# Three changes to one encoder-layer kernel: x in column chunks behind unread matmuls, latent heads mixed with output-projection tiles, differential heads mixed with pieces

**Trace summary.** How to read it: one execution, slowest core, us unless ns; L and a number is a source line. 1 busy time by engine, 2 the same in 40 slices (tenths; PEclk the granted TensorE clock), 3 DMA queues, 4 the chain that set the end, 5 groups by cost and what they waited for, 6 DMA issues and landing times.

```text
span 2472.3 us, 36686 instructions
## 1 busy us (share of the span) xinstructions
PE 2416.7 (98%) x16259; PEld 2376.2 (96%) x16259; DVE 1187.2 (48%) x895; ACT 802.5 (32%) x690; POOL 139.6 (6%) x61
## 2 busy tenths in 40 slices
PE   7999999999999999999999989999999999999998
PEld 5999999999999999989899779999999999999998
DVE  6444444444444447455584237444444444444445
ACT  3322322232223224343433334322322332223223
POOL 2000000000000001000000001000000000000001
PEclk9999999999999999999999899999999999999999
DMA  5444444444444444525243114444444444444441
GB/s 195 154 148 143 150 153 152 143 146 152 153 147 144 150 153 149 169 79 184 70 148 126 51 47 141 151 142 150 153 153 145 145 152 153 150 143 149 153 153 60
DMA packets 178896, 345.98 MB, mean 140 GB/s; under 512 B 10383, under 2 KB 17046, under 8 KB 178518
## 3 DMA queue, kind: packets, MB, share of 16 engines
q1 hardware_dynamic: 175942, 337.11, 40.9%
q0 software_dynamic: 2160, 7.60, 0.9%
q10 hardware_dynamic: 736, 0.41, 0.1%
HBM read 339.45 MB, written 5.65 MB: 140 GB/s over the span
## 4 chain that ended last, share of the span: by engine, by line
PE 94%; DVE 4%; ACT 1%; DMA 0%; issue 0%; SPq 0%; DVEq 0%; ACTq 0%
PE ps L1222 30%; PE ps L1224 30%; PE ps L1223 30%; DVE mov_lo L835 2%; DVE w_lo L818 1%; ACT work L636 0%; PE ps L1298 0%; DMA work<-in_x_sample 0%; PE ps L1602 0%; PE ps L1617 0%; PE ps L1258 0%; PE ps L1614 0%; PE ps L1578 0%; PE ps L1451 0%; PE ps L1586 0%
## 5 line engine op out<-in xcount | busy, mean ns | idle before, releaser
L1222 PE MATMUL ps<-mov_hi,w_hi 128*128 128x320 f32 x3568 | 1107.2, 310 | 9.6 <-DVE w_lo L818 8.5
L1223 PE MATMUL ps<-mov_lo,w_hi 128*128 128x320 f32 x3568 | 1103.4, 309 | 0.0
L1224 PE MATMUL ps<-mov_hi,w_lo 128*128 128x320 f32 x3568 | 1103.3, 309 | 0.0
L818 DVE TENSOR_TENSOR w_lo<-raw,w_hi 128x2048 fp32r<-128x2048 f32 x313 | 717.4, 2292 | 744.9 <-ACT w_hi L505 744.8
L505 ACT CAST w_hi<-raw 128x2048 fp32r<-128x2048 f32 x313 | 596.7, 1906 | 1425.7 <-PE ps L1224 1425.6
L1222 PEld LDWEIGHTS ps<-mov_hi,w_hi 128*128 128x128 f32 x3568 | 670.6, 188 | 12.8 <-issue 10.2
L1223 PEld LDWEIGHTS ps<-mov_lo,w_hi 128*128 128x128 f32 x3568 | 670.7, 188 | 0.5
L1224 PEld LDWEIGHTS ps<-mov_hi,w_lo 128*128 128x128 f32 x3568 | 670.6, 188 | 0.0
L1222 PE MATMUL ps<-h_hi,w_hi 128*128 128x320 f32 x1488 | 462.4, 311 | 4.7 <-DVE h_lo L907 4.7
L1223 PE MATMUL ps<-h_lo,w_hi 128*128 128x320 f32 x1488 | 462.1, 311 | 0.0
L1224 PE MATMUL ps<-h_hi,w_lo 128*128 128x320 f32 x1488 | 462.0, 310 | 0.0
(11 more groups left out here) (199 smaller groups left out, 787.8 us busy)
## 6 DMA issues: line engine op xcount, KB each, us to landing
raw<-in_ffn_w_gate SPq DMA_DIRECT2D x88, 1024.0 KB, 5.0
raw<-in_ffn_w_up SPq DMA_DIRECT2D x88, 1024.0 KB, 5.0
raw<-in_ffn_w_down SPq DMA_DIRECT2D x88, 1024.0 KB, 5.0
raw<-in_w_in SPq DMA_DIRECT2D x28, 1024.0 KB, 5.2
raw<-in_w_out SPq DMA_DIRECT2D x16, 1024.0 KB, 5.1
raw<-in_mla_w_uq SPq DMA_DIRECT2D x12, 256.0 KB, 4.0
raw<-in_w_in SPq DMA_DIRECT2D x4, 640.0 KB, 4.0
work<-in_x_prompt SPq DMA_DIRECT2D x2, 1024.0 KB, 6.5
```

What stands on the lines that cost most here:

```text
L818: dve.tensor_tensor(w_lo[:, n % SPLIT_SLOTS, :], raw[:, n % RAW_SLOTS, :], w_hi[:, n % SPLIT_SLOTS, :].bitcast(F32), ALU.subtract).then_in ...
L1222: pe.matmul(out, w[0], x[0], start=first, stop=False)
L1223: pe.matmul(out, w[0], x[1], start=False, stop=False)
L1224: return pe.matmul(out, w[1], x[0], start=False, stop=last)
```

**Timings so far.**

- median of 3 runs: 2474.5 us (2468.34 to 2477.76)
- the profiled execution: 2474.09 us
- its span in the profile: 2472.3 us
- mean granted TensorE clock: 0.994
- PE, DVE, ACT, POOL busy: 98%, 48%, 32%, 6%
- HBM read: 339.45 MB

**Task.**

```
x += 0.5 * SwiGLU_1(RMSNorm(x))            # width 5632
h  = RMSNorm(x); z = h @ w_in              # q | k | v | c_q | c_kv | k_rope, 3904 columns
A  = differential attention(q, k, v)       # 8 heads: softmax1 - lam * softmax2, ALiBi, chunk mask
B  = latent attention(c_q, c_kv, k_rope)   # 8 heads, w_uq and w_ukv expand the latents
x += concat(A, B) @ w_out                  # 2048 x 2048
x += 0.5 * SwiGLU_2(RMSNorm(x))
y  = RMSNorm(x)
```

**Patch.**

**x in column chunks, unread matmuls first.** x is loaded in four column chunks of 512 (all three row blocks each), and behind the first chunk the first weight unit in four quarters. The gains are issued by ACT, the lambda vectors by POOL. PE begins with ten 128 x 128 fp32 matmuls of `ones` whose result nobody reads. Unit 0 runs k block by k block as the tiles and quarters get ready, ACT and DVE read the turned x from PSUM, and the chunks 1 to 3 are turned in the middle of units 0 to 2. The first norm's sums come from ACT in token layout (`sum_x`); three small products in the middle of unit 3 spread the scale factors (`spread_rstd`), instead of `add_up`.

```
+            def x_load(q):
+                cols = slice(UC * q, UC * q + UC)
+                for t, (r0, rows) in enumerate(TOK):
+                    src = x_prompt[0, r0:r0 + rows, cols] if t < 2 else x_sample[0, :, cols]
+                    sp.dma_start(wk(X_TOK + t * D + UC * q, UC, slice(0, rows)), src).then_inc(x_in[q], 16)
...
+            def first_from_x():
+                def first_ready(k):
+                    pe.wait_ge(x_lo, k + 1)
+                    pe.wait_ge(first_lo if k < UK - 1 else lo_done, k + 1 if k < UK - 1 else 1)
+                unit(0, 0, 0, 0, mov(0), True, False, tile_ready=first_ready, between={8: lambda: turn_x(1)})
+                for q in range(1, 4):
+                    pe.wait_ge(x_lo, 4 * q + 4)
+                    unit(q, 0, 0, 0, mov(q), False, q == 3,
+                         between={8: lambda q=q: turn_x(q + 1)} if q < 3 else {8: spread_rstd})
...
+            pe.wait_ge(ones_set, 1)
+            for _ in range(10):
+                pe.matmul(ps[:, 7, 0:P], ones[:, :], ones[:, :], start=True, stop=True)
             pe.wait_ge(id_in, 16)
-            for t in range(3):
-                pe.wait_ge(x_in[t], 16)
-            turn_x(0)
             pe.wait_ge(gains_in, 16 * 7)
             pe.wait_ge(lam_in, 16 * 4)
...
+            turn_x(0)
             pe.wait_ge(gains_set, 2)
```

```
                 for h in range(h0, h0 + HB):
-                    if h == h0 + HB - 1:
-                        pe.wait_ge(biased, h + 1)
-                        z_unit(3 * hf + 3, 0)
                     da_transpose(h)
                     if h + 2 < h0 + HB:
                         da_scores(h + 2)
+                    z_tile(3 * hf + 3, 0, 4 * (h - h0), 4 * (h - h0) + 4)
                     da_values(h)
+                pe.wait_ge(biased, h0 + HB)
```

```
+                c0 = HEADS + 2 * hb
+                value_job(0)
+                pe.wait_ge(job_drained, jk + 8)
+                mla_scores(c0)
+                for t in range(1, 7):
+                    value_job(t)
+                mla_scores(c0 + 1)
+                pe.wait_ge(job_drained, jk + 15)
+                mla_transpose(c0)
+                fill(0)
+                mla_values(c0)
+                fill(1)
+                fill(2)
+                mla_transpose(c0 + 1)
+                fill(3)
+                mla_values(c0 + 1)
...
+            for j in range(8):
+                if j == 1:
+                    pe.wait_ge(o_lo_done, 6)
+                out_unit(U_OB + j, GR_OB + j, 2 + j // 4, frees=(j == 0))
```

More of the change, by code:

```diff
@@ L173, in build @@
         cc_in = sem("cc_in")
+        first_hi = sem("first_hi")
+        first_lo = sem("first_lo")
         hi_done = sem("hi_done")
@@ L252, in x_bank @@
         def x_bank(j):
-            return j if j < 4 else 4 + j % 4
+            return 4 + j % 4
         def y_bank(n):
@@ new lines, in copy_x, with x_tiles_lo, x_norm @@
+            def copy_x(j):
+                dve.tensor_copy(xT[:, j, :], ps[:, x_bank(j), 0:T]).then_inc(x_copied, 1)
+            def x_tiles_lo(q):
+                for j in range(4 * q, 4 * q + 4):
+                    x_tile_lo(j)
+                    copy_x(j)
+            def x_norm():
+                dve.wait_ge(x_sums, 3)
+                dve.tensor_scalar(xs[:, 0:3], xs[:, 0:3], 1.0 / D, EPS, ALU.mult, ALU.add).then_inc(x_mean, 1)
+                dve.wait_ge(x_root, 1)
+                y, a, v = xs[:, 3:6], xs[:, 6:9], xs[:, 0:3]
+                link(dve.reciprocal(y, y))
+                link(dve.tensor_tensor(a, y, y, ALU.mult))
+                link(dve.tensor_tensor(a, a, v, ALU.mult))
+                link(dve.tensor_scalar(a, a, -0.5, 1.5, ALU.mult, ALU.add))
+                link(dve.tensor_tensor(a, a, y, ALU.mult))
+                dve.wait_ge(ones_set, 1)
+                for t, (r0, rows) in enumerate(TOK):
+                    last = dve.tensor_scalar(wk(F_ACC + P * t, P, slice(0, rows)), ones[0:rows, :],
+                                             xs[0:rows, 6 + t:7 + t], None, ALU.mult)
+                last.then_inc(x_rstd, 1)
@@ L947, in _ @@
+            for j in range(4):
+                copy_x(j)
             ffn(0, 0, 0)
@@ L1224, in triple, with unit @@
                 return pe.matmul(out, w[1], x[0], start=False, stop=last)
-            def unit(n, i, g, gi, moving, first, last, tiles=4, tile_ready=None, frees=False):
-                pe.wait_ge(lo_done, n + 1 + 12 * i)
+            def unit(n, i, g, gi, moving, first, last, tiles=4, tile_ready=None, frees=False, between=None):
+                if n:
+                    pe.wait_ge(lo_done, n + 1 + 12 * i)
                 if first and g >= 2:
@@ L1237, in unit @@
                          [(m, k) for k in range(UK) for m in range(tiles)])
-                for m, k in order:
+                for at, (m, k) in enumerate(order):
                     if tile_ready is not None and m == 0:
                         tile_ready(k)
+                    if between is not None and at in between:
+                        between[at]()
                     c = UC * k + P * m
```

371 lines of the change are left out of this document (222 added, 149 removed).

**Estimate beforehand.** PE, busy 2416.7 of 2472.3 us, bounds the kernel; only its idle time and low-clock stretches can shrink. Start 13.8, differential heads 6.7 and latent heads 21.4 make 41.9 us off 2474.1: 2432 us, range 2423 to 2445.

**Effect.** The edit saved 1.7% of the run time.

The changed kernel takes 2429.4 us (median of 4 runs, 2428.23 to 2430.65) where the kernel before takes 2473.9. The ratio on record for the runs is 0.9831, 95% interval 0.9817 to 0.9844 (the two medians alone give 0.9820). The forecast was 2432 us, between 2423 and 2445. The profiled execution took 2430.65 us, its span 2428.6, against 2474.09 and 2472.3 before: 43.7 us of span went.

A forecast was written before the change was run, and what follows sets the result against it.

The forecast's parts named there:

- The start: Up to the first gate group: its end comes at 50.7 us instead of 64.5, saving 13.8 us.
- The chain: At the start, from parameters landed at 8.1 us to the first tile at 12.2 us: 4.1 us.
- the dense stretch: PE's work from the first unit to the first gate group's end: 38.5 us after the change, 35.0 before.
- The differential heads: Pieces of twelve matmuls before the eight value products cover PE's waits over the two halves, saving 6.7 us.
- entering a piece costs some 0.11 us: In the differential heads, each piece's longer first matmul costs some 0.11 us, eight times, 0.9 us subtracted.
- The latent heads: Four fills per pair of heads remove PE's waits and the low clock behind them, saving 21.4 us.
- The clock's 9.6: In the latent heads, work that ran at half clock runs at full clock without the idle stretch: 9.6 us back.
- Late parameters: At the start, parameters land at 13.6 us behind x and weights; the start gives 8.3, 2437.5 us; chance 0.12.
- a cold first unit: The clock rises too late in unit 0, slowing its other half and the turn; 2437 us; chance 0.10.
- ACT as the latent heads' bound: Value copies and exponentials share ACT's queue; the 2.84 us waits and low clock return; 2447 us; chance 0.08.
- a low clock through the differential heads: The clock falls there and stays low through both halves, costing 57 us; 2489 us; chance 0.03.
- mere shifting: Tile loads or fill weights come late, PE stops about as long, within 12 us of present time; chance 0.03.

The follow-up runs named there:

- start alone: Kernel before with only the new x loading, quartered first weights, moved parameter issues, unread matmuls and ACT norm sums; 2456.3 us.
- tile in one go: Changed kernel with the first tile of z groups 3 and 6 whole ahead of each half's last head instead of in four pieces; 2449.0 us.
- fills later: Changed kernel with the latent heads' second, third and fourth fill moved behind the second pair's transposes, all fills in one PSUM bank; 2436.3 us.
- early start with waits filled: early_start with nine unread 128x128 matmuls in the wait of 2.36 us at the end of each feed-forward part; 2426.4 us.
- early_start: Changed kernel with sixteen unread matmuls, early ACT table load, DVE's low parts ahead of its copies, ACT's first row sum one chunk later; 2427.6 us.

**Why the prediction was right.**

**The start: 13.8 forecast, 14.6 in the two traces.** The parameters were PE's gate, the lambda vectors on POOL the last of them, as the step had it: at 7.58 us instead of 8.1, a vector 4.0 us from issue to landing, as taken:

```profile
work<-in_da_lambda_q POOLq DMA_DIRECT2D x2, 0.2 KB, 3.5
work<-in_da_lambda_k POOLq DMA_DIRECT2D x2, 0.2 KB, 4.0
```

In four other traces with this start (start alone, tile in one go, fills later, early start with waits filled) the last to land was a gain of ACT's queue, so neither queue alone is the gate. The Trainium skill (DMA: Bandwidth & Descriptors, "Anatomy of one DMA — SWDGE (gpsimd) path") would have had the lambda vectors land some 2 us sooner by its fixed cost; the trace decides for the longer time. The chain took 4.3 instead of 4.1, the dense stretch 38.0 instead of 38.5. Of the 0.8 us that the term was short, 0.7 is luck: the low clock lasted 3.3 us in this execution's first unit and 4.7 in the one before. Over all traces the drain came at 64.6 us on average without the new start (five traces) and at 50.3 with it (six): 14.2.

**The differential heads: 6.7 forecast, 8.2 measured.** The mechanism held, and no tile was late. Two terms were mis-sized. The 0.55 us left in a half's third head is 0.20 in one half and nothing in the other. And "entering a piece costs some 0.11 us", eight times, is wrong: the first matmul of a piece is longer (0.41 against 0.31), but it overlaps the work before it by as much, and a value product behind a piece takes 2.02 us where behind a wait it took 2.12. A wait costs its length and a restart.

**The latent heads: 21.4 forecast, 22.7 measured.** The same term again: I charged 0.7 for changes of operand kind and should have credited 0.6 for restarts (value products 4.07 instead of 4.17, transposes 2.75 instead of 2.86). The clock's 9.6 was 9.65 in that execution. But as a gain over the median it was too much, since the fall of 20.5 us was one execution's; 6.8 is what the medians give. The cause was named too narrowly: "it fell to half during the first 2.84 us wait" was true of that trace, yet with that wait filled the falls stayed, and only with the shorter ones filled as well they went.

**What the sum lacked.** The falls behind the waits of 2.35 us, 1.5 us each, in 10 of 26 cases: 3.1 us in this trace, none in that of the kernel without unread matmuls, whose span is 2426.1. Two stretches costed at nothing gained 0.6 us each; 0.4 of the first is a wait of 0.24 us at 64.72 us, with its restart, that is gone. The falls nearly cancelled these and the 3.6 us by which the three parts were short: 1.8 us are left between the two profiles (43.7 against 41.9), 2.6 by the medians. That the sum came so near is partly luck.

**The rivals.** Late parameters, a cold first unit, ACT as the latent heads' bound, a low clock through the differential heads and mere shifting: none came. In the second, the ten matmuls' effect was indeed gone before unit 0, but hardly by the transposes: early_start, where PE had no wait of 2.2 us ahead of them, kept the clock up through 2.7 us of them. The fourth's mechanism exists in part, though not here: with the tile in one go and ACT's new order kept, the clock fell in both halves behind waits of 2.9 us, but came back after 10.2 us.

**What to carry to other kernels.**

In this kernel a wait of PE was worth its length, a restart of some 0.1 us, and a chance of a stretch at half clock behind it; dense work of the kernel's own, cut small and set right ahead of the waiting product, took all three, and in the latent heads even unread matmuls took the last. The length of a low-clock stretch in one profile is that execution's: read the mean granted clock of all runs before it enters a sum. When a start is made faster, look at what lands next before warming up for it.

**What the runs showed of the hardware.**

The clock fell behind waits as short as 1.53 us, in some executions and not in others: behind waits of 2.35 us in 10 of 26 cases, within or behind those of 2.8 to 2.9 us in seven of eight, and never behind the 0.75 to 1.49 us waits of the differential heads. In the output of three traces it also fell where PE had not waited. Low clock is most of the kernel's scatter: of fifteen runs of the kernel before on one chip, the three at a mean clock of 0.998 took 2467.6 to 2468.5 us, the two at 0.991 and 0.992 2478.5 and 2477.4. The rise in the first unit took 3.0 to 5.9 us of dense work for the same instructions. Matmuls of ones whose result nobody reads raised the clock (at 5.0 us, begun at 1.0) and held it; the 2.7 us of transposes ahead of early_start's first unit held it, and in the output of two traces transposes alone brought it back. Why a given wait is followed by a fall in one execution and not in the next is left open.
